# Weight splits of six heads moved from GpSimd to VectorE, and three steps reordered on ScalarE, in an eight-core encoder kernel

## What was changed

The low parts of q and g of heads 2 to 7 are made by VectorE; GpSimd keeps that of g of head 0 alone. In heads 2 to 6 VectorE makes those of q and g right ahead of `log_sigmoids`, which waits for ScalarE's logs; that of q of head 7 is the `low(BLK["g", hd] + 1)` of head 6, and that of g of head 7 comes ahead of that of f of head 7. GpSimd's three loads are written behind its only split; its list had them there before too. In ScalarE's list the state copy of head 0 goes ahead of `gate_values(1)`, the value copy of head 1 goes ahead of `mixed_high(0)`, and the square of head 1's output goes ahead of `decays(2)`.

```diff
 def low_on_vector(n):
-    return n >= BLK_OUT_A or A_ORDER[n][0] in "fi" or A_ORDER[n] in (("q", 0), ("q", 1), ("g", 1))
+    return n >= BLK_OUT_A or A_ORDER[n] != ("g", 0)
...
             for n in POOL_BLOCKS:
-                if n == BLK["q", 2]:
-
-                    pool.wait_ge(S.x_lo, KB + 1)
...
                 low(n)
+
+            pool.wait_ge(S.x_lo, KB + 1)
...
             gate_logs(1)
             keys_by_token(0)
             high(BLK["f", 2])
+            keep_state(0)
             gate_values(1)
-            keep_state(0)
             high(BLK["i", 2])
             decays(1)
             square_output(0)
             silu_log(1)
             output_rms(0)
+            values_by_token(1)
             mixed_high(0)
...
                 silu_sigmoid(p)
                 high(BLK["q", hd])
-                values_by_token(p)
+                if hd > 2:
+                    values_by_token(p)
                 high(BLK["g", hd])
...
                 keep_state(p)
+                if hd == 2:
+                    square_output(p)
                 decays(hd)
-                square_output(p)
+                if hd > 2:
+                    square_output(p)
...
                 local_negative(hd)
+                low(BLK["q", hd])
+                low(BLK["g", hd])
                 log_sigmoids(hd)
                 keep_scores(p)
-                if low_on_vector(BLK["g", hd] + 1):
-                    low(BLK["g", hd] + 1)
+                low(BLK["g", hd] + 1)
...
             hd, p = HEADS - 1, HEADS - 2
+            low(BLK["g", hd])
             low(BLK["f", hd])
```

More of the change, by code:

```diff
@@ L439, in _ @@
             for n in POOL_BLOCKS:
-                if n == BLK["q", 2]:
-                    pool.wait_ge(S.x_lo, KB + 1)
[L443 to L447, removed]
-                low(n)
+                low(n)
+            pool.wait_ge(S.x_lo, KB + 1)
+            pool.wait_ge(S.x_squared, KB)
+            pool.wait_ge(S.x_mean, 1)
+            pool.dma_start(x1_tok[:], x_own).then_inc(S.residual_loaded, 16)
+            pool.dma_start(x_halo[:], x_t[:, :, PRE:PRE + CHUNK]).then_inc(S.residual_loaded, 16)
+            pool.dma_start(gain_a[:], gain_a_row.partition_broadcast(P)).then_inc(S.residual_loaded, 16)
             pool.wait_ge(S.mixed_lo_ready, HEADS)
```

## What the kernel has to compute

```python
def hgrn2_mixer(h, w_in, lower_bound, gn_gain, w_out):
    proj = h @ w_in
    q_raw, f_raw, i_raw, gate = jnp.split(proj, 4, axis=-1)
    q = jax.nn.silu(to_heads(q_raw))
    f_pre = to_heads(f_raw)
    v = to_heads(i_raw)
    log_f = jnp.logaddexp(jnp.log(lb), jnp.log1p(-lb) + jax.nn.log_sigmoid(f_pre))
    k = (1.0 - lb) * jax.nn.sigmoid(-f_pre)
    b = jnp.cumsum(log_f, axis=3)
    ...
    o = o_inter + o_intra
    o = o * lax.rsqrt(jnp.mean(o * o, axis=-1, keepdims=True) + RMS_EPS)
    ...
    return (o * jax.nn.silu(gate)) @ w_out
```

## Baseline

| what | value |
|---|---|
| time, median of 3 runs | 373.16 us (372.97 to 373.3) |
| the profiled execution's own time | 372.96 us |
| its span on the slowest core | 371.4 us (cores 369.0 to 371.4) |
| granted TensorE clock | 0.99 of full speed on this core |
| TensorE busy | 351.1 us (95%) |
| VectorE busy | 263.8 us (71%) |
| ScalarE busy | 201.7 us (54%) |
| GpSimd busy | 39.3 us (11%) |
| the chain that ended last | TensorE 76%, VectorE 8%, issue 5%, ScalarE 5% |
| low parts by GpSimd (L437) | 13, 2495 ns each |
| low parts by VectorE (L1248) | 21, 1220 ns each |
| high parts by ScalarE (L915) | 34, 1041 ns each |

### Profiler output for the unedited kernel

One profiled execution on the slowest core, in us unless ns is written; L12 is line 12 of the kernel. 1 busy time (PEld: TensorE's weight loads), 2 busy tenths in 40 slices (PEclk: granted clock), 3 DMA queues, 4 the chain that ended last, 5 costly groups with the idle time before them and its releaser, 6 DMA issues.

```text
span 371.4 us, 6159 instructions; the slowest of 8 cores (369.0 to 371.4 us)
## 1 busy us (share of the span) xinstructions
PE 351.1 (95%) x2042; PEld 289.3 (78%) x2042; DVE 263.8 (71%) x472; ACT 201.7 (54%) x318; POOL 39.3 (11%) x29
## 2 busy tenths in 40 slices
PE   6799999799989999999999999999999999999894
PEld 5488798687878888888888888898787865588672
DVE  2499499778595787759596776977468737599633
ACT  3694848535635452663546265465285338486922
POOL 2100400005001300500050041220000010000000
PEclk9999999999998999999999999999999999999999
DMA  6995182311210410311050123122305999950001
GB/s 167 293 326 191 57 240 72 115 49 56 67 58 11 159 33 26 109 62 58 1 172 0 58 64 107 59 64 106 114 2 184 288 323 292 315 240 3 0 2 56
DMA packets 12014, 42.72 MB, mean 115 GB/s; under 512 B 1248, under 2 KB 1520, under 8 KB 11856
## 3 DMA queue, kind: packets, MB, share of 16 engines
q1 hardware_dynamic: 11232, 39.35, 32.8%
q0 software_dynamic: 752, 2.99, 2.9%
HBM read 41.81 MB, written 0.52 MB: 114 GB/s over the span
## 4 chain that ended last, share of the span: by engine, by line
PE 76%; DVE 8%; issue 5%; ACT 5%; DMA 3%; SPq 1%; DVEq 1%; ACTq 0%
PE ps L458 15%; PE ps L460 14%; PE ps L459 14%; PE ps L482 6%; PE ps L569 5%; PE ps L743 4%; PE ps L515 3%; DMA x_raw<-x_t 3%; PE ps L483 3%; PE ps L533 2%; PE ps L505 1%; PE ps L779 1%; PE ps L469 1%; PE ps L831 1%; DVE run L1373 1%
## 5 line engine op out<-in xcount | busy, mean ns | idle before, releaser
L458 PE MATMUL ps<-h,w_hi 128*128 128x512 f32 x224 | 90.2, 403 | 0.0
L460 PE MATMUL ps<-h,w_lo 128*128 128x512 f32 x224 | 87.6, 391 | 0.0
L459 PE MATMUL ps<-h,w_hi 128*128 128x512 f32 x224 | 87.4, 390 | 0.0
L437 POOL TENSOR_TENSOR w_lo<-raw,w_hi 128x1024 fp32r<-128x1024 f32 x13 | 32.3, 2495 | 191.5 <-ACT w_hi L915 191.5
L460 PEld LDWEIGHTS ps<-h,w_lo 128*128 128x128 f32 x224 | 42.2, 188 | 9.1
L458 PEld LDWEIGHTS ps<-h,w_hi 128*128 128x128 f32 x224 | 42.2, 188 | 8.5 <-issue 0.2
L459 PEld LDWEIGHTS ps<-h,w_hi 128*128 128x128 f32 x224 | 42.3, 189 | 8.3 <-issue 0.2
L482 PE MATMUL ps<-h,w_hi 128*128 128x384 f32 x128 | 39.8, 376 | 0.1
L915 ACT CAST w_hi<-raw 128x1024 fp32r<-128x1024 f32 x34 | 35.3, 1041 | 1.5 <-PE ps L460 1.5
L483 PE MATMUL ps<-h,w_lo 128*128 128x192 f32 x128 | 32.7, 255 | 0.0
L1248 DVE TENSOR_TENSOR w_lo<-raw,w_hi 128x1024 fp32r<-128x1024 f32 x21 | 25.6, 1220 | 2.3 <-ACT w_hi L915 2.2
(11 more groups left out here) (263 smaller groups left out, 678.7 us busy)
## 6 DMA issues: line engine op xcount, KB each, us to landing
raw<-weights SPq DMA_DIRECT2D x38, 512.0 KB, 3.4
w_q<-weights SPq DMA_DIRECT2D x4, 1024.0 KB, 11.8
x_raw<-x_t SPq DMA_DIRECT2D x7, 512.0 KB, 10.9
raw<-weights SPq DMA_DIRECT2D x1, 2048.0 KB, 12.7
w_gate_late<-weights SPq DMA_DIRECT2D x1, 2048.0 KB, 24.9
w_out<-weights SPq DMA_DIRECT2D x1, 2048.0 KB, 30.6
w_q<-weights SPq DMA_DIRECT2D x1, 2048.0 KB, 15.6
raw<-weights SPq DMA_DIRECT2D x1, 1024.0 KB, 15.2
```

The source lines that it names most:

```text
L437: pool.tensor_tensor(lo, raw[:, n % RAW_SLOTS], hi.bitcast(F32), ALU.subtract).then_inc(S.w_lo_pool, 1)
L458: pe.matmul(dst, w[0], v[0], start=start, stop=False)
L459: pe.matmul(dst, w[0], v[1], start=False, stop=False)
L460: return pe.matmul(dst, w[1], v[0], start=False, stop=stop)
```

## Timing with the edit

New time over old: 0.985, so faster.

The changed kernel takes 367.84 us (367.2 to 368.36, 4 runs) against 373.23 us (372.97 to 373.95, 4 runs): a ratio of 0.985, 95% interval 0.983 to 0.987, or 5.4 us less. The prediction was 368.9 us, 4.3 us less.

A forecast was written before the change was run, and what follows sets the result against it. TensorE, busy 95% of the span, was taken to bound the kernel. Three waits, 2.3 + 1.8 + 0.6 = 4.7 us, less about 0.4 coming back, gave 373.16 - 4.3 = 368.9 us, range 367.6 to 370.9.

The forecast's parts named there:

- the three waits would go, 4.7 us: Mixer A: TensorE's waits for head 0's state copy, a square and head 1's value copy vanish, 2.3 + 1.8 + 0.6 us.
- 0.4 us would come back as other waits: TensorE in mixer A: about 0.4 us of the 4.7 us gain is lost to waits that come back.
- nothing but waits was to be gained: Whole kernel: the sum counted only TensorE's waits, 4.7 us less about 0.4, with no term for its clock.
- the splits fit into VectorE's wait for the logs: VectorE, per head: two more splits, 2.4 us, fall into its 3.33 us wait for the logs and fit.
- VectorE comes out some 2 us ahead in each head: VectorE, per head: with GpSimd's splits and their collision gone, it gains about 2 us despite the added splits.
- the moved splits give no time of their own but keep the gains: Heads 3 to 6: TensorE doesn't wait for VectorE, so no gain of its own; it stops new waits replacing three gains.
- the splits could reach TensorE and make it slower: Heads 2 to 6: half of 2.4 us of splits delays TensorE in each, 6 us against 4.3: 374.9 us; slower 0.05.
- the later weights would move along: After mixer A: loads of later weights start when TensorE is through with it, so they move along with it.

## Afterwards

### Why the prediction was right, and where its sum was short

**The main cause.** TensorE no longer waits for ScalarE in heads 0 to 2. Before, it waited 2.3 us for head 0's state copy, 1.8 us (1.1 us on five of the eight cores) for head 1's square and 0.6 us (three cores) for head 1's value copy; after, for none. On six cores its clock had also fallen behind one of these waits, which cost 1.5 to 3.0 us more; five of them waited less afterwards (3.4 us in all, not 4.7). From the key transposes of head 0 to those of head 7 the cores took 223.5 to 225.2 us before and 218.7 to 218.8 us after. With the state copy alone put back where it was, the kernel took 371.82 us against 367.84: one 0.25 us copy behind a step that waits is worth 4.0 of the 5.4 us. The new order pays only together with the moved splits: by itself it took the kernel to 372.74 us, since VectorE's collisions with GpSimd then made TensorE wait elsewhere.

**That the three waits would go, 4.7 us.** Right. All three were gone on all eight cores, and head 0's state copy ended at 70.10 us, 2.0 us before TensorE got to head 0's output. But only three of the eight cores had waited 4.7 us; the other five had waited 2.3 + 1.1 = 3.4 us. With head 1's square alone put back the wait was 1.1 us again.

**That 0.4 us would come back as other waits.** This step failed: none did. The value copy ended 0.14 us before TensorE wanted it.

**That nothing but waits was to be gained.** This is the term that was missing. The sum had 4.7 - 0.4 = 4.3 us; the kernel gained 5.4. By the stretch from head 0 to head 7 two cores gained 4.7 us by waits alone, three 3.4 by waits and 1.5 by the clock, and three, among them the slowest, 6.4 us, of which 1.7 or 3.0 is the clock: 5.4 us in the mean. So the time came out near the lower end of the stated range, 367.6 to 370.9 us, by a gain that no term of the sum stood for. The granted clock stood in the profile before: 0.53 from 110 to 113 us on the slowest core, 0.50 from 74 to 80 us on core 4, each right behind one of the waits. With the state copy put back, all cores waited 2.3 to 2.4 us; three kept their clock and were 2.0 to 2.2 us slower than the changed kernel, three lost some 3.6 us and two over 5 us. The time is that of the slowest core, so a fall on one core can be enough to lengthen it. The Trainium skill, in "TensorE: Matmul & The Clock Gate", Part 1, says that the chip sets this clock by how busy TensorE has been recently. The trace agrees in that every fall in this stretch stood right behind a wait of 1.8 us or more, and the kernel after, with no wait over 0.2 us there, has none.

**That the splits fit into VectorE's wait for the logs.** Right: 2.35 us of splits went into a wait of 3.33 us, of which 1.07 us was left in the same head, and TensorE's wait for a split stayed 0.2 us.

**That VectorE comes out some 2 us ahead in each head.** Right in the main. It does 14.6 us more of splits and is busy for 9.8 us less, so the collisions with GpSimd had cost it 14.6 + 9.8 = 24.4 us; over six heads it is 1.6 us ahead in each. The operations themselves bear this out: those that ran beside GpSimd's splits took 4.3 to 4.4 us longer than after the change in each of heads 2 to 6, and one for head 7 2.2 us longer, 23.9 us in all. Less the 2.4 us of splits that is 1.9 to 2.0 us ahead in each of heads 2 to 6. The Trainium skill, in "Trainium Architecture — The Big Picture", "What this means for kernel authors", calls what VectorE and GpSimd share an exclusive lock and not a split of bandwidth. The trace agrees: beside GpSimd's splits a 0.25 us operation took 2.38 us, about as long as one of those splits (4.83 us for two).

**That the moved splits give no time of their own but keep the gains.** Right, and it matters more than the sentence let see. The moved splits alone gave 373.44 us and the new order alone 372.74 us, where the kernel before took 373.39 us beside them; both together gave 367.84 us, from 373.23: nothing, 0.7 us, 5.4 us. With the order alone TensorE reached head 1's output earlier, and VectorE, held up for 4.4 us by GpSimd, had put off ScalarE's state copy of head 1 to 103.44 us from 99.04. So 2.7 us of wait and, in head 3, 1.3 us more took back what had been won. With the splits of head 2 alone moved, all but 0.8 us of it was kept.

**That the splits could reach TensorE and make it slower.** They didn't: TensorE's wait for a split was 0.2 us before and after.

**That the later weights would move along.** Right as far as the spans show it: what lies outside the stretch from head 0 to head 7 took 145.9 us in the mean over the cores before and after.

What stays open is why the clock fell on some cores and not on others behind the same 2.3 us wait. The value copy of head 1, a wait of 0.6 us, was not put back by itself. What the splits of heads 4 to 7 are worth by themselves is open too; the runs show no wait there either way.

### What to carry to other kernels

Find the short step that TensorE waits for and see what stands ahead of it in its engine's list: a 0.25 us copy behind a step that waits for a third engine cost 4.0 us. Then ask which engine the others lean on once TensorE is earlier, since two parts that are worth 0 and 0.7 us alone can be worth 5.4 us together. And when a wait of TensorE is priced, read the granted clock right behind it on every core, not only the wait.

### What the runs showed of the hardware

- A wait of TensorE of 2.3 us was followed by a fall of the granted clock (0.50 from 74 to 80 us on core 4) on five of eight cores in the kernel before, on five of eight with the state copy put back, and on six of eight with the splits moved alone; a fall cost 1.5 to 3.2 us in all. Behind a wait of 1.8 us one core of three showed a fall, behind one of 2.7 us (the new order alone) only two of eight, and behind a single wait of 1.1 us none of eight.
- In the kernel before, later waits were shorter where the clock had fallen: the square's wait was 1.8 us on cores that had kept their clock until then and 1.1 us on the others, after a fall of 1.5 us as after one of 3.0. So the price of a fall and the waits of a core without one don't add up.
- While GpSimd ran a split of 2.4 to 2.6 us, a VectorE operation that takes 0.25 or 0.35 us elsewhere took 2.38 to 2.54 us, and another one again as much with the second split. VectorE counts as busy in this time (71% of the span with these collisions, 69% with 12 splits more and none of them), so its busy share hides the loss.
